# Up projections of two MLPs: all 16 column pairs by seven products, the first two of each run ahead of the rest

## The chip, the cores and the metric

The kernel runs on one core of a Trainium2 chip. The metric is the device time of one execution in microseconds. The profile is of one execution; its stretches are in us from the start of the span.

## The reference

Two transformer blocks in a row on one sequence of 1024 tokens of width 1024, in fp32. Each ends in an MLP with a squared ReLU; in between lie a retention and sliding-window block and a block with forgetting attention, whose v projection (512 columns) is also touched.

```python
# block 1, the end
h = rmsnorm(x, pre_mlp_norm)
u = square(relu(h @ w_up))                  # w_up 1024 x 4096
x = x + rmsnorm(u @ w_down, post_mlp_norm)
# block 2
h = x @ w_in_2                              # u, q, k, v, forget logits
...
x = layer_norm(ALPHA * x + mix, ln1_g, ln1_b)
hid = square(relu(x @ w_mlp1))              # 1024 x 4096
x = layer_norm(ALPHA * x + hid @ w_mlp2, ln2_g, ln2_b)
```

## The kernel before

Every engine has a program of its own, written out by hand; semaphores named by `up(...)` and waited for by `ok(...)` order them. An fp32 product is three float32r matmuls (`mm3`, lines 643 to 645): each operand is kept as a high part (`hi`, made by a copy on ScalarE) and a low part (`lo`, the rest, by a subtraction on VectorE).

**Pieces.** Most weights come in pieces of 128 x 1024. SyncE (SP) fetches a piece to one of three `raw` buffers, ScalarE writes `whi`, VectorE `wlo` (`split`, lines 1143 and 1740), in five slots. `Feed` says where in its program each engine splits which piece: `piece` takes the next, `ahead(n)` splits up to n, `done` splits on. A split stands in its engine's order like any other instruction.

**The MLP.** `up_order` is the front: 6 of the 32 column blocks of `w_up` (`NSTD`) are multiplied in the standard way, a `half_product` being 8 x 3 matmuls of 128 x 512 for one half of the tokens. The first five do their first half while the last token tiles of the norm are still on the way: after each, TensorE turns one more tile (`transposes`, line 704), which ScalarE copies (`hi`) and VectorE subtracts (`lo`). The norm's stages are `Pipeline`s; `rest` is what is left of one when the front starts, and each engine pushes it once per turn (on ScalarE and VectorE ahead of the turn's splits). Then VectorE and ScalarE make sums of the quarters of the hidden tokens (`sums_of_h`: T1 to T4, 128 x 2048 each, with high and low parts) and those of the first pair's weights.

The other 26 blocks go as 13 pairs by a Strassen-Winograd scheme (`strassen`): a pair of column blocks against two halves of the tokens is seven products of 4 x 3 matmuls, in three PSUM chains: `a` (A11 with both halves of the features: P1, then the block C11), `b` and `c`, with weight sums s13, s24 and a22 (`weight_sums`, `weights_*`) made on VectorE and ScalarE one pair ahead, from a fetch of 1 MB (`fetch_pair`, `rawp`). VectorE adds P1 to the other chains' banks (r12, r22, r21), ScalarE applies ReLU and square, VectorE forms four sums of the blocks of u (`sums_of_u`), and SP stores blocks and sums to DRAM (`ud`). For the three standard pairs SP fetches the blocks back and VectorE forms the sums (`sums_of_std`). The down projection (seven phases of eight steps) reads all of it back.

**The v projection** of block 2 runs over token tiles in two column halves, `token_product` with 256 columns, from pieces of 512 rows x 256 columns.

Of the kernel before, what the change touches and what calls it, by code (L numbers as in the profile page):

```python
# [6 lines left out]
F32 = mybir.dt.float32  # L7
# [8 lines left out]
NT = 8  # L16
# [4 lines left out]
NPIECES = 102  # L21
CAT = 88
NSTD = 6
NSTART = 5
NPAIRS = 16 - NSTD // 2
# [5 lines left out]
def constants():  # L31
# [248 lines left out]

def rows_group(feed, row_product, name, ks, spec, after=None, between=nothing):
# [129 lines left out]
def build(nc, I, out, sg, cd, yd, xd, ud):  # L411
    with ExitStack() as ctx:
        return programs(nc, ctx, I, out, sg, cd, yd, xd, ud)


def programs(nc, ctx, I, out, sg, cd, yd, xd, ud):
# [19 lines left out]
    def split_pair(name):  # L436
# [78 lines left out]
    a1h, a1l = ([at(f"a1{n}{i}", o, [128, 1024], F32R) for i, o in enumerate(os)] for n, os in (("h", (FO + 44, WO)), ("l", (FO + 48, WO + 20))))  # L515
    s13h, s13l = ([at(f"s13{n}{i}", o, [128, 1024], F32R) for i, o in enumerate(os)]
                  for n, os in (("h", (FO + 52, WO + 4)), ("l", (FO + 56, WO + 24))))
    s24h, s24l = ([at(f"s24{n}{i}", o, [128, 1024], F32R) for i, o in enumerate(os)]
                  for n, os in (("h", (FO + 60, WO + 8)), ("l", (FO + 64, WO + 28))))
    a22h, a22l = ([at(f"a22{n}{i}", o, [128, 512], F32R) for i, o in enumerate(os)]  # L520
                  for n, os in (("h", (FO + 68, WO + 12)), ("l", (FO + 70, WO + 32))))
# [5 lines left out]
    r22, p1 = (at(n, HO + o, [128, 512]) for n, o in (("r22", 10), ("p1", 14)))  # L527
    us = [at(f"us{i}", HO + o, [128, 512]) for i, o in enumerate((34, 38, 42, 46))]
    fstd = [*f11, f21, f22]

    xu = [at("xu0", WO + 36, [128, 2, 512]), at("xu1", RO + 8, [128, 2, 512])]
# [76 lines left out]
    def v_tiles(vh, t):  # L608

        if vh:  # L610
            return [(vrest[:, 2:6, t, :], 0, 4)]
        return [(v01[:, :, 128 * t:128 * t + 128], 0, 2), (vrest[:, 0:2, t, :], 2, 2)]
# [2519 lines left out]
```

## Time and profile before

| | |
|---|---|
| runs | 2556.26 us median of 3 (2555.17 to 2556.28) |
| the profiled execution | 2556.62 us, span 2554.8 us |
| TensorE busy | 98% of the span, 12072 matmuls, granted clock 0.999 |
| VectorE, ScalarE, GpSimd busy | 58%, 41%, 7% |
| DMA | 347.6 MB, mean 136 GB/s |

Shares are means over stages; they tell which engine to look at, not what a change is worth. Matmuls are pipelined, so that the time of one in the rows is longer than the distance between two. An idle time stands in brackets behind the instruction that ended it, with the engine that released it.

### The profile page before, as it was taken

The page shows a single profiled execution, that of the slowest core. Times are in us where ns is not written, and L with a number is a line of the kernel's source. Part 1 is how long each engine was busy: PE and PEld are TensorE (multiplying, and loading weights), DVE is VectorE, ACT ScalarE, POOL GpSimd, SP SyncE. Part 2 cuts the span into 40 slices and gives each one's busy share as a digit, 9 for nine tenths or more (in the row PEclk, how much of TensorE's full clock was granted, in tenths as well). Part 3 has the DMA queues.
Part 4 walks back from the last instruction along what each step waited for, and adds up shares of the span by engine and source line. Part 5 has one row for each costly group of instructions (what it writes and reads, how often), then busy time and mean ns, then how long its engine had stood idle before and what let it go on. Part 6 is the DMA issues. An engine that isn't in the chain of part 4 may idle for free.

```text
span 2554.8 us, 30682 instructions
## 1 busy us (share of the span) xinstructions
PE 2510.1 (98%) x12072; PEld 2080.0 (81%) x12072; DVE 1474.2 (58%) x2153; ACT 1056.8 (41%) x1698; POOL 189.9 (7%) x173
## 2 busy tenths in 40 slices
PE   7999999999999999999999999999999999999998
PEld 6777888888888788888888887876788888888886
DVE  4345223223533777766664754358768676576668
ACT  4344322222322544444434542358526444444433
POOL 0000000000020300000000110145111000000000
PEclk9999999999999999999999999999999999999999
DMA  4121211111422426547875542101313364588554
GB/s 166 66 75 66 75 42 40 36 34 59 156 83 74 149 77 220 188 158 262 307 252 188 181 158 65 34 20 41 112 53 128 142 228 140 178 320 326 186 190 168
DMA packets 129679, 347.59 MB, mean 136 GB/s; under 512 B 13152, under 2 KB 13408, under 8 KB 129408
## 3 DMA queue, kind: packets, MB, share of 16 engines
q1 hardware_dynamic: 129536, 345.63, 38.7%
q8 instruction: 96, 1.57, 0.2%
q14 instruction: 47, 0.39, 0.0%
HBM read 256.91 MB, written 85.52 MB: 134 GB/s over the span
## 4 chain that ended last, share of the span: by engine, by line
PE 90%; DVE 5%; issue 2%; ACT 1%; DMA 1%; POOL 1%; SPq 0%; DVEq 0%; ACTq 0%; POOLq 0%
PE bank L643 28%; PE bank L645 28%; PE bank L644 28%; DVE PAl L2407 1%; DVE st L2402 1%; PE bank L704 1%; POOL accX L2588 1%; PE bank L754 1%; PE bank L821 1%; PE bank L1070 1%; PE bank L831 0%; PE bank L825 0%; PE bank L789 0%; ACT PAh L1680 0%; DVE wlo L1740 0%
## 5 line engine op out<-in xcount | busy, mean ns | idle before, releaser
L1740 DVE TENSOR_TENSOR wlo<-raw,whi 128x1024 fp32r<-128x1024 f32 x102 | 125.2, 1234 | 253.3 <-ACT whi L1143 252.7
L643 PE MATMUL bank<-hhi,whi 128*128 128x512 f32 x608 | 249.2, 410 | 1.7 <-DVE hlo L1765 1.7
L645 PE MATMUL bank<-hhi,wlo 128*128 128x512 f32 x608 | 238.8, 393 | 0.0
L644 PE MATMUL bank<-hlo,whi 128*128 128x512 f32 x608 | 238.7, 393 | 0.0
L1143 ACT ACTIVATE whi<-raw 128x1024 fp32r<-128x1024 f32 x102 | 106.6, 1054 | 102.2 <-PE bank L645 86.2
L643 PEld LDWEIGHTS bank<-hhi,whi 128*128 128x128 f32 x608 | 115.0, 189 | 29.4 <-issue 6.7
L645 PEld LDWEIGHTS bank<-hhi,wlo 128*128 128x128 f32 x608 | 114.8, 189 | 25.3
L644 PEld LDWEIGHTS bank<-hlo,whi 128*128 128x128 f32 x608 | 115.1, 189 | 22.5
L1448 ACT ACTIVATE r<-r 128x512 f32<-128x512 f32 x78 | 49.0, 629 | 134.1 <-DVE r L2225 97.6
L643 PE MATMUL bank<-yhi,whi 128*128 128x512 f32 x192 | 74.9, 390 | 0.0
L645 PE MATMUL bank<-yhi,wlo 128*128 128x512 f32 x192 | 74.7, 389 | 0.0
L644 PE MATMUL bank<-ylo,whi 128*128 128x512 f32 x192 | 74.7, 389 | 0.0
L643 PE MATMUL bank<-whi,hhi 128*128 128x256 f32 x256 | 74.2, 290 | 0.0
L645 PE MATMUL bank<-whi,hlo 128*128 128x256 f32 x256 | 72.4, 283 | 0.0
L644 PE MATMUL bank<-wlo,hhi 128*128 128x256 f32 x256 | 72.4, 283 | 0.0
L643 PE MATMUL bank<-uw0bh,uw0ah 128*128 128x512 f32 x176 | 68.5, 389 | 0.0
L645 PE MATMUL bank<-uw0bh,uw0al 128*128 128x512 f32 x176 | 68.5, 389 | 0.0
L644 PE MATMUL bank<-uw0bl,uw0ah 128*128 128x512 f32 x176 | 68.5, 389 | 0.0
L643 PE MATMUL bank<-uw1bh,uw1ah 128*128 128x512 f32 x176 | 68.5, 389 | 0.0
L644 PE MATMUL bank<-uw1bl,uw1ah 128*128 128x512 f32 x176 | 68.5, 389 | 0.0
L645 PE MATMUL bank<-uw1bh,uw1al 128*128 128x512 f32 x176 | 68.5, 389 | 0.0
L2597 POOL TENSOR_TENSOR accX<-accX,acc 128x1024 f32<-128x1024 f32 x8 | 20.1, 2514 | 604.6 <-DVE acc L2284 604.6
(477 smaller groups left out, 7183.3 us busy)
## 6 DMA issues: line engine op xcount, KB each, us to landing
ra<-ud_d SPq DMA_DIRECT2D x112, 512.0 KB, 4.5
raw<-wp_d SPq DMA_DIRECT2D x102, 512.0 KB, 3.6
rbh<-wp_d SPq DMA_DIRECT2D x64, 512.0 KB, 5.3
rawp<-wp_d SPq DMA_DIRECT2D x26, 1024.0 KB, 5.8
ud_d<-us SPq DMA_DIRECT2D x104, 256.0 KB, 5.6
rbw<-wp_d SPq DMA_DIRECT2D x48, 512.0 KB, 3.6
ud_d<-f SPq DMA_DIRECT2D x76, 256.0 KB, 2.0
rbx<-wp_d SPq DMA_DIRECT2D x32, 512.0 KB, 7.6
```

The costliest lines, as they stand in the source:

```text
L643: e.matmul(P, sh, mh, start=first, stop=False, skip_group_check=more)
L644: e.matmul(P, sh, ml, start=False, stop=False, skip_group_check=more)
L645: return e.matmul(P, sl, mh, start=False, stop=last, skip_group_check=more)
L704: i = e.transpose(P[:, 128 * j:128 * j + 128], src[:, 128 * k:128 * k + 128], ident[:, :])
L754: i = e.matmul(P[:, 256 * (m % 2) + j0:256 * (m % 2) + 256], qs[64 * g:64 * g + 64, m, 128 * n:128 * n + 128], ks[64 * g:64 * g + 64, 128 ...
L821: x = e.matmul(P[:, 0:256], ss[n % 2][:, :], rv[i][:, n, :], start=True, stop=n == 0)
L1070: x = e.transpose(P[:, 128 * ii:128 * ii + 128], Pu[u % 2][ii][:, 128 * k:128 * k + 128], ident[:, :])
L1143: e.activation(whi[n % SLOTS][:, :], raw[n % RAWS][:, :], ACT.Copy).then_inc(*up("whi", n))
L1448: e.activation(r[:, :], r[:, :], ACT.Relu).then_inc(*up("relu", tag, name, p))
L1740: e.tensor_tensor(out=wlo[n % SLOTS][:, :], in0=raw[n % RAWS][:, :], in1=whi[n % SLOTS][:, :].bitcast(F32), op=ALU.subtract).then_inc(*up( ...
L2402: e.tensor_reduce(st[:, m:m + 1], psum[:, b:b + w], AXIS.X, ALU.min).then_inc(*up("mn", u, ii))
L2407: e.tensor_tensor(out=PAl[n % 3][:, c], in0=bank_of("pt", n)[:, c], in1=PAh[n % 3][:, c].bitcast(F32), op=ALU.subtract).then_inc(*free("pt ...
```

## The change

- Front: no standard products. For each of 16 pairs (`NPAIRS`) TensorE does `first` (P1: 4 x 3 matmuls, tokens 0 to 511) and `second` (4 x 3 more on the same bank: C11), staggered: f(0) f(1), then in turn f(j+1) s(j-1). Their weights come as 16 pieces per MLP instead of 6.
- ScalarE copies P1 out of the bank and makes C11; SP stores both (`fd`, `ud`). In the pairs SP fetches them back (`fetch_first`, `xu`).
- The pairs have five products each, in the order b, c, b, c, b; their weight sums are kept three times instead of twice.
- Banks 4 to 7 are for the front's products, 0 to 3 for the norm's transposes; a transpose stands behind each turn's products, as before behind each half-product.
- `sums_of_h` is spread over the turns of the front in another order; what SP does in the pairs and at their end is reordered; the sums of the three standard pairs are gone.
- v projection: one pass of 512 columns (`token_wide`) instead of two of 256.

```diff
-NPIECES = 102
-CAT = 88
-NSTD = 6
-NSTART = 5
-NPAIRS = 16 - NSTD // 2
+NPIECES = 122
+CAT = 98
+NPAIRS = 16
...
+def token_wide(feed, wide_product, name, spec):
+    ns = [feed.piece("V", name, k) for k in range(4)]
+    for t in range(NT):
+        wide_product(ns, t, spec)
+        if t == 7:
+            for n in ns:
+                feed.done(n)
+        yield
...
-def up_order(feed, half_product, name, specs, rest, side, lead=False):
-    feature_major_start(feed, half_product, name, specs[:NSTART], rest, side, lead, 4)
-    for m in range(NSTART, NSTD):
-        for _ in feature_major(feed, half_product, name, m, specs[m]):
+def up_order(feed, name, first, second, rest, side, lead=True, more=2):
+    ns = []
+    feed.held = True
+    for j in range(NPAIRS):
+        if lead and next(rest, "end") == "end":
             next(side, None)
+        for p in (0, 1) if j == 0 else range(j + 1, min(j + 2, NPAIRS)):
+            ns.append(feed.piece("F", name, 2 * p))
+            feed.ahead(min(feed.cur + more, ns[0] + SLOTS) if j < 2 else feed.cur + more)
+            first(ns[p], p)
+        for p in range(max(j - 1, 0), j if j < NPAIRS - 1 else NPAIRS):
+            second(ns[p], p)
+            feed.done(ns[p])
+        if not lead:
+            next(rest, None)
+    feed.held = False
+    run(rest)
+    run(side)
...
+    s13h, s13l, s24h, s24l, a22h, a22l = ([at(f"{n}{i}", o + kb, [128, w], F32R) for i, o in enumerate((FO + 52, WO, WO + 20))]
+                                          for n, kb, w in (("s13h", 0, 1024), ("s13l", 4, 1024), ("s24h", 8, 1024), ("s24l", 12, 1024),
+                                                           ("a22h", 16, 512), ("a22l", 18, 512)))
...
-            up_order(feed, half_product, up_name, [(("up" + tag, m), hi, lo, None if m else ready) for m in range(NSTD)], rest, iter(()))
+            first_banks = {}
+            def first(n, p):
+                wh, wl = whi[n % SLOTS], wlo[n % SLOTS]
+                P, free = ring.open("sa" + tag, p, 0, bank=4 + p % 4)
+                first_banks[p] = tally.banks[("sa" + tag, p, 0)]
+                e.wait_ge(*ok("wlo", n))
+                e.wait_ge(*free)
+                if p == 0:
+                    e.wait_ge(*ok(*ready(0)))
+                for k in range(4):
+                    c = slice(128 * k, 128 * k + 128)
+                    i = mm3(P[:, :], wh[:, c], wl[:, c], hi[:, k, 0:512], lo[:, k, 0:512], k == 0, k == 3)
+                i.then_inc(*ring.full("sa" + tag, p, 0))
+            def second(n, p):
+                wh, wl = whi[n % SLOTS], wlo[n % SLOTS]
+                P, free = ring.open("sa" + tag, p, 1, bank=first_banks[p])
+                e.wait_ge(*free)
+                for k in range(4, 8):
+                    c = slice(128 * k, 128 * k + 128)
+                    i = mm3(P[:, :], wh[:, c], wl[:, c], hi[:, k, 0:512], lo[:, k, 0:512], False, k == 7, True)
+                i.then_inc(*ring.full("sa" + tag, p, 1))
+            ring.turn(range(4))
+            up_order(feed, up_name, first, second, rest, iter(()), lead=False)
+            ring.turn(range(8))
...
-                e.wait_ge(*ok("a1l", tag, p))
-                product("a", 0, a1h[b], a1l[b], 0, *part(0, 0))
                 e.wait_ge(*ok("a1l", tag, "s24", p))
                 if p == 0:
                     e.wait_ge(*ok("Tl", tag, 1))
                 product("b", 0, s24h[b], s24l[b], 0, *total(1))
-                product("a", 1, a1h[b], a1l[b], 512, *part(4, 0))
                 e.wait_ge(*ok("a1l", tag, "s13", p))
+                if p == 0:
+                    e.wait_ge(*ok("Tl", tag, 0))
+                product("c", 0, s13h[b], s13l[b], 0, *total(0))
                 if p == 0:
                     e.wait_ge(*ok("Tl", tag, 2))
                 product("b", 1, s13h[b], s13l[b], 512, *total(2))
-                if p == 0:
-                    e.wait_ge(*ok("Tl", tag, 0))
-                product("c", 0, s13h[b], s13l[b], 0, *total(0))
+                product("c", 1, s24h[b], s24l[b], 512, lambda k: hi[:, 4 + k, 512:1024], lambda k: lo[:, 4 + k, 512:1024])
                 e.wait_ge(*ok("a1l", tag, "a22", p))
                 if p == 0:
                     e.wait_ge(*ok("Tl", tag, 3))
                 product("b", 2, a22h[b], a22l[b], 0, *total(3))
-                product("c", 1, s24h[b], s24l[b], 512, *part(4, 512))
...
+            def first(n, p):
+                e.wait_ge(*ok("full", "sa" + tag, p, 0))
+                if p > 1:
+                    e.wait_ge(*ok("uo", tag, "p1", p - 2))
+                e.activation(p1s[p % 2][:, :], bank_of("sa" + tag, p, 0)[:, :], ACT.Copy).then_inc(*free("sa" + tag, p, 0))
+            def second(n, p):
+                e.wait_ge(*ok("full", "sa" + tag, p, 1))
+                if p:
+                    e.wait_ge(*ok("usq", tag, "11", p - 1))
+                e.activation(r11[:, :], bank_of("sa" + tag, p, 1)[:, :], ACT.Relu).then_inc(*free("sa" + tag, p, 1))
+                e.wait_ge(*ok("free", "sa" + tag, p, 1))
+                if p > 1:
+                    e.wait_ge(*ok("uo", tag, "11", p - 2))
+                e.activation(f11[p % 2][:, :], r11[:, :], ACT.Square).then_inc(*up("usq", tag, "11", p))
...
-                    weights_s13(p + 1)
+                    weights_a22(p + 1)
                 else:
                     u_high(0)
                     u_high(1)
-                squared_11(p)
+                if p:
+                    squared("21", p - 1, r21, f21)
                 if more:
                     weights_s24(p + 1)
-                else:
+                    weights_s13(p + 1)
+                squared("22", p, r22, f22)
+                if not more:
                     w_high(0)
-                squared("22", p, r22, f22)
+                squared("12", p, r12[p % 2], r12[p % 2])
...
                 e.wait_ge(*ok("Ts", tag, "a", 1))
                 sum_step(1, T2, part(lo, 4, 512), ALU.add, "s")
+                sum_low(0)
+                yield
                 e.wait_ge(*ok("Ts", tag, "s", 1))
                 sum_step(3, part(hi, 4, 0), T2, ALU.subtract, "a")
-                yield
-                e.wait_ge(*ok("Ts", tag, "a", 3))
+                weight_sums(0)
+                yield
                 sum_low(1)
+                weights_a22(0)
                 sum_step(2, part(hi, 4, 512), part(hi, 0, 512), ALU.subtract, "a")
                 yield
-                weight_sums(0)
-                yield
-                weights_a(0)
-                yield
                 sum_step(2, part(lo, 4, 512), part(lo, 0, 512), ALU.subtract, "b")
-                yield
                 e.wait_ge(*ok("Ts", tag, "b", 2))
                 sum_step(2, T3, fTh[2][:, :, :], ALU.add, "s")
                 yield
-                sum_step(3, T4, part(lo, 4, 0), ALU.add, "s")
-                yield
-                sum_low(0)
-                yield
                 weights_s24(0)
                 weights_s13(0)
                 yield
+                e.wait_ge(*ok("Ts", tag, "a", 3))
+                sum_step(3, T4, part(lo, 4, 0), ALU.add, "s")
                 sum_low(2)
+                yield
+                yield
+                sum_low(3)
                 yield
...
+            def block_21(p):
+                e.wait_ge(*ok("full", "sb" + tag, p, 2))
+                e.tensor_tensor(out=r21[:, :], in0=bank_of("sb" + tag, p, 2)[:, :], in1=xu[p % 2][:, 0, :], op=ALU.add).then_inc(
+                    *free("sb" + tag, p, 2))
+                tally.alias(("c21", tag, p), ("free", "sb" + tag, p, 2))
             def strassen(p):
                 more = p + 1 < NPAIRS
                 pb, pc = (lambda n, x=x: bank_of("s" + x + tag, p, n)[:, :] for x in "bc")
+                p1, r = xu[p % 2][:, 0, :], r12[p % 2]
                 if p:
-                    finish_12(p - 1)
-                    if more:
-                        weight_sums(p + 1)
-                        weights_a(p + 1)
+                    block_21(p - 1)
+                if more:
+                    weight_sums(p + 1)
+                    weights_a22(p + 1)
+                else:
+                    u_low(0)
+                    u_low(1)
                 e.wait_ge(*ok("full", "sb" + tag, p, 0))
-                e.wait_ge(*ok("free", "sa" + tag, p, 0))
+                e.wait_ge(*ok(f"xu{p % 2}", tag, p))
                 if p > 1:
                     e.wait_ge(*ok("uo", tag, "12", p - 2))
-                e.tensor_tensor(out=r12[p % 2][:, :], in0=pb(0), in1=p1[:, :], op=ALU.add).then_inc(*free("sb" + tag, p, 0))
-                if p == 0:
-                    sum_low(3)
-                    weight_sums(1)
-                else:
+                e.tensor_tensor(out=r[:, :], in0=pb(0), in1=p1, op=ALU.add).then_inc(*free("sb" + tag, p, 0))
+                if p:
                     sums_of_u(p - 1)
-                if more and p:
-                    weights_s13(p + 1)
-                e.wait_ge(*ok("full", "sb" + tag, p, 1))
-                e.tensor_tensor(out=r22[:, :], in0=pb(1), in1=p1[:, :], op=ALU.add).then_inc(*free("sb" + tag, p, 1))
-                if p == 0:
-                    weights_a(1)
-                    weights_s13(1)
+                e.wait_ge(*ok("full", "sc" + tag, p, 0))
+                if p:
+                    e.wait_ge(*ok("usq", tag, "22", p - 1))
+                e.tensor_tensor(out=r22[:, :], in0=pc(0), in1=p1, op=ALU.add).then_inc(*free("sc" + tag, p, 0))
                 if more:
                     weights_s24(p + 1)
+                e.wait_ge(*ok("full", "sb" + tag, p, 1))
+                e.wait_ge(*ok("free", "sc" + tag, p, 0))
+                e.tensor_tensor(out=r22[:, :], in0=pb(1), in1=r22[:, :], op=ALU.add).then_inc(*free("sb" + tag, p, 1))
+                tally.alias(("c22", tag, p), ("free", "sb" + tag, p, 1))
+                if more:
+                    weights_s13(p + 1)
                 else:
                     w_sum(0)
-                    u_low(0)
-                    u_low(1)
-                e.wait_ge(*ok("full", "sc" + tag, p, 0))
-                e.wait_ge(*ok("free", "sb" + tag, p, 1))
-                e.tensor_tensor(out=r22[:, :], in0=pc(0), in1=r22[:, :], op=ALU.add).then_inc(*free("sc" + tag, p, 0))
-                tally.alias(("c22", tag, p), ("free", "sc" + tag, p, 0))
-                if 2 <= p < 5:
-                    sums_of_std(p - 2)
+                e.wait_ge(*ok("full", "sc" + tag, p, 1))
+                e.wait_ge(*ok("free", "sb" + tag, p, 0))
+                e.tensor_tensor(out=r[:, :], in0=pc(1), in1=r[:, :], op=ALU.add).then_inc(*free("sc" + tag, p, 1))
+                tally.alias(("c12", tag, p), ("free", "sc" + tag, p, 1))
                 if not more:
                     w_low(0)
-                e.wait_ge(*ok("full", "sb" + tag, p, 2))
-                e.tensor_tensor(out=r21[:, :], in0=pb(2), in1=p1[:, :], op=ALU.add).then_inc(*free("sb" + tag, p, 2))
-                tally.alias(("c21", tag, p), ("free", "sb" + tag, p, 2))
...
+            up_order(feed, up_name, nothing, nothing, rest, sums_of_h())
             for p in range(NPAIRS):
                 strassen(p)
+            block_21(last)
...
+            def first(n, p):
+                e.wait_ge(*ok("free", "sa" + tag, p, 0))
+                e.dma_start(fd[p], p1s[p % 2][:, :]).then_inc(*up(("uo21", "uo22")[p % 2], tag, "p1", p, by=16))
...
+            def second(n, p):
+                u_out(f"uoa{p % 2}", ("11", p), A21, p, f11[p % 2], "usq", tag, "11", p)
+            def fetch_first(p):
+                e.wait_ge(*ok("uo", tag, "p1", p))
+                e.wait_ge(*ok("uo", tag, "11", p))
+                e.wait_ge(*(ok("us", tag, S3, p - 2) if p > 1 else ok("full", norm, 7, 1)))
+                e.dma_start(xu[p % 2][:, 0, :], fd[p]).then_inc(*up(f"xu{p % 2}", tag, p, 0, by=16))
+                e.dma_start(xu[p % 2][:, 1, :], ud[A21, p]).then_inc(*up(f"xu{p % 2}", tag, p, by=16))
...
+            def first_pairs():
+                for _ in range(5):
+                    yield
+                fetch_first(0)
+                fetch_first(1)
+                yield
+                for _ in range(3):
                     yield
                 fetch_pair(1)
                 yield
-            up_order(feed, half_product, up_name, [std_out(m) for m in range(NSTD)], then_pair(), second_pair(), lead=True)
+            up_order(feed, up_name, first, second, then_pair(), first_pairs(), more=0)
             for p in range(NPAIRS):
                 if p:
...
                     pair_out("21", p - 1)
                 if p + 2 < NPAIRS:
                     fetch_pair(p + 2)
-                elif p == last:
-                    e.wait_ge(*ok("a1l", tag, "a22", p))
-                    e.wait_ge(*ok("ws", tag, 4, p))
...
+                elif p < last:
+                    e.wait_ge(*ok("a1l", tag, "a22", last))
+                    e.wait_ge(*ok("ws", tag, 4, last))
                     for s in range(3):
                         fetch_u(s)
+                else:
                     fetch_w(0)
+                if p:
+                    sums_out(p - 1, (0, S1), (2, S3))
+                    if p < last:
+                        fetch_first(p + 1)
+                    sums_out(p - 1, (1, S2), (3, S4))
+                if p == last:
                     fetch_w(1)
-                if p:
-                    pair_out("12", p - 1)
-                    sums_out(p - 1)
-                if 2 <= p < 5:
-                    std_sums_out(p - 2)
-                if 1 <= p < 4:
-                    std_again(p - 1)
-            fetch_w(2)
-            pair_out("22", last)
+                    fetch_w(2)
+                    fetch_u(3)
+                    fetch_w(3)
+                pair_out("22", p)
+                pair_out("12", p)
             pair_out("21", last)
-            pair_out("12", last)
-            sums_out(last)
+            sums_out(last, (0, S1), (2, S3), (1, S2), (3, S4))
```

## Rows read from the trace of the kernel before

**Rows 1.** Busy time by stage: stretch, length, five engines, granted clock, DMA share, GB/s.
```profile
870.80:942.40 71.60, 69.31 (x322) 57.47 (x322) 59.56 (x53) 38.13 (x57) 5.28 (x3) 1.00 0.31 107
942.40:1190.20 247.80, 247.80 (x1094) 204.96 (x1093) 167.53 (x226) 116.31 (x169) 0.00 (x0) 1.00 0.53 181
```
**Rows 2.** Timeline of TensorE, last pair of the first MLP: start, duration, instruction.
```profile
1171.14 0.39 PE L643 MATMUL bank<-h2hi,a1h 128*128 128x512 f32 x1
...
1190.18 0.39 PE L643 MATMUL bank<-uw0bh,uw0ah 128*128 128x512 f32 x1
```
**Rows 3.** Timeline of TensorE, front of the first MLP.
```profile
870.84 0.41 PE L643 MATMUL bank<-h2hi,whi 128*128 128x512 f32 x1
...
876.33 1.03 PE L704 MATMUL bank<-ident,hs 128*128 128x128 f32 x8
877.12 0.47 PE L643 MATMUL bank<-h2hi,whi 128*128 128x512 f32 x1
...
886.01 0.50 PE L643 MATMUL bank<-h2hi,whi 128*128 128x512 f32 x1 [2.29 <-DVE wlo L1740]
```
**Rows 4.** Timeline of VectorE at the same place.
```profile
872.20 1.22 DVE L1740 TENSOR_TENSOR wlo<-raw,whi 128x1024 fp32r<-128x1024 f32 x1 [0.47 <-ACT whi L1143]
...
883.55 2.41 DVE L1740 TENSOR_TENSOR wlo<-raw,whi 128x1024 fp32r<-128x1024 f32 x1
```
**Rows 5.** Timeline of TensorE, front of the second MLP.
```profile
1924.21 0.47 PE L643 MATMUL bank<-zhi,whi 128*128 128x512 f32 x1
...
1936.91 0.47 PE L643 MATMUL bank<-zhi,whi 128*128 128x512 f32 x1
...
1942.49 1.03 PE L704 MATMUL bank<-ident,lx 128*128 128x128 f32 x8
```
**Rows 6.** Timeline of VectorE, front of the second MLP.
```profile
1935.51 1.23 DVE L1740 TENSOR_TENSOR wlo<-raw,whi 128x1024 fp32r<-128x1024 f32 x1 [1.09 <-ACT whi L1143]
...
1946.14 1.23 DVE L1740 TENSOR_TENSOR wlo<-raw,whi 128x1024 fp32r<-128x1024 f32 x1 [1.10 <-ACT whi L1143]
1947.90 2.29 DVE L2045 TENSOR_TENSOR T1hf<-zlo 128x2048 f32<-128x2048 f32 x1 [0.54 <-DMA xd_d<-accX]
```
**Rows 7.** Timeline of VectorE, the first sums of the hidden tokens, first MLP.
```profile
900.62 2.29 DVE L2045 TENSOR_TENSOR T1hf<-h2lo 128x2048 f32<-128x2048 f32 x1
902.83 2.28 DVE L2045 TENSOR_TENSOR T1lf<-h2hi 128x2048 f32<-128x2048 f32 x1
```
**Rows 8.** Timeline of VectorE, weight sums and low parts in a late pair.
```profile
1152.90 0.68 DVE L2057 TENSOR_TENSOR s13f<-rawp 128x512 f32<-128x512 f32 x1
1153.50 0.69 DVE L2058 TENSOR_TENSOR s13f<-rawp 128x512 f32<-128x512 f32 x1
...
1155.43 1.22 DVE L2067 TENSOR_TENSOR a1l<-rawp,a1h 128x1024 fp32r<-128x1024 f32 x1
1156.57 0.68 DVE L2069 TENSOR_TENSOR a22l<-rawp,a22h 128x512 fp32r<-128x512 f32 x1
```
**Rows 9.** DMA: rawp's landing over all 26; issues from 960 to 1170.
```profile
DMA to landing us min/median/max: 4.8/5.8/8.2
...
xu<-ud_d SPq DMA_DIRECT2D x12, 256.0 KB, 4.2
```
**Rows 10.** Matmuls of the v projection with whi: count, ns, first and last start.
```profile
L643 PE MATMUL bank<-whi,yhi x128: 278/283/283, 1640.0 to 1685.8; 128*128 128x256 f32 x128
```
**Rows 11.** Timeline of ScalarE, VectorE and TensorE where the v projection ends.
```profile
1686.31 0.38 ACT L1645 ACTIVATE vrest<-bank 128x256 fp32r<-128x256 f32 x1 [2.49 <-PE bank L645]
...
1686.73 0.43 DVE L2364 TENSOR_TENSOR vrest<-bank,vrest 128x256 fp32r<-128x256 f32 x1 [2.45 <-ACT vrest L1645]
...
1687.25 0.30 PE L1057 MATMUL bank<-KH,QS 128*128 128x128 f32 x1 [0.98 <-issue]
```
**Rows 12.** Timeline of SP and VectorE at the last pair of the first MLP.
```profile
1176.77 1.77 SPq L2861 DMA_DIRECT2D rbx<-wp_d  x4
...
1186.83 1.21 DVE L2177 TENSOR_TENSOR uw0bl<-Tw,uw0bh 128x1024 fp32r<-128x1024 f32 x1
```

More of the change, by code:

```diff
@@ L1433, in weights_a, with weights_a22 @@
+            def weights_a22(p):
+                b, rawp = p % 3, rawp1 if p else rawp0
+                e.wait_ge(*ok("rawp", tag, p))
+                e.wait_ge(*(ok("pair" + tag, p - 3) if p > 2 else ok("piece", end - 1) if p else ok("full", norm, 7, 1)))
                 e.activation(a22h[b][:, :], rawp[:, 1, 512:1024], ACT.Copy).then_inc(*up("a1h", tag, "a22", p))
             def weights_s13(p):
-                b = p % 2
+                b = p % 3
                 e.wait_ge(*ok("ws", tag, 3, p))
@@ L1549, in sums_of_h @@
                 yield
-                e.wait_ge(*ok("a1l", tag, "a22", 0))
+                yield
                 sum_high(3)
                 yield
-            side = sums_of_h()
-            up_order(feed, half_product, up_name, [std_product(m) for m in range(NSTD)], rest, side, lead=True)
-            run(side)
+            up_order(feed, up_name, first, second, rest, sums_of_h())
             for p in range(NPAIRS):
@@ L1560, in mlp @@
             w_high(1)
-            squared("12", last, r12[last % 2], r12[last % 2])
             for i in range(STEPS_DOWN):
@@ L2052, in weight_sums @@
             def weight_sums(p):
-                b, rawp = p % 2, rawp1 if p else rawp0
+                b, rawp = p % 3, rawp1 if p else rawp0
                 s13, s24 = f13[b], f24[b]
                 e.wait_ge(*ok("rawp", tag, p))
-                e.wait_ge(*(ok("pair" + tag, p - 2) if p > 1 else ok("piece", first - 1) if p else ok("full", norm, 7, 1)))
+                e.wait_ge(*(ok("pair" + tag, p - 3) if p > 2 else ok("piece", end - 1) if p else ok("full", norm, 7, 1)))
                 e.tensor_tensor(out=s13[:, 0:512], in0=rawp[:, 1, 0:512], in1=rawp[:, 1, 512:1024], op=ALU.add).then_inc(*up("ws", tag, 1, p))
@@ L2243, in mlp @@
-            up_order(feed, half_product, up_name, [None] * NSTD, rest, side, lead=True)
-            run(side)
+            up_order(feed, up_name, nothing, nothing, rest, sums_of_h())
             for p in range(NPAIRS):
                 strassen(p)
+            block_21(last)
             w_sum(1)
-            finish_12(last)
             w_low(1)
@@ L2789, in mlp @@
         def mlp(tag, up_name, rest, i, norm, early, late):
[L2790 to L2791 removed]
+            end = feed.cur + NPAIRS
+            feed.cap = end - RAWS
             last = NPAIRS - 1
@@ L2833, in fetch_pair @@
                 elif p:
-                    e.wait_ge(*ok("wlo", first - 1))
+                    e.wait_ge(*ok("wlo", end - 1))
                 else:
@@ L2970, in sync_program @@
         feed.cap = CAT
-        for vh in range(2):
-            run(token_major(feed, nothing, "v_2", 256 * vh, None))
+        run(token_wide(feed, nothing, "v_2", None))
         def duplicates(t):
```

226 lines of the change are left out of this document (67 added, 159 removed), and 2 rows, old and new, of the table CHAINS.

## Prediction

> **What bounds the kernel now.** I read the busy time by stage first [rows 1]. In the seven-product stage of the first MLP TensorE is busy for all of 247.8 us, VectorE for 167.5, ScalarE for 116. So a matmul taken out there is worth its full pitch, until VectorE can't follow. The front ahead of it (the standard projections beside the norm's last transposes) has TensorE busy for 69.3 of 71.6 us, VectorE for 59.6. Second, the pitch: the last pair of the first MLP has 84 matmuls from 1171.14 to 1190.18 [rows 2], 0.2267 us each; the "busy" 0.39 us of a matmul is its pipelined length and no cost. Third, TensorE's timeline in both fronts [rows 3, 5], for the matmul that had to wait: at 886.01, 2.29 us, for the VectorE half of a weight split. Fourth, VectorE's timeline at the same place [rows 4, 6]: how late are the splits? That view decides this case.
>
> Names: f(p) and s(p) are the two halves of a pair's first product (12 matmuls each, 2.72 us); T4 to T7 are the transposes of the norm's last token tiles, 0.79 us each (876.33 to 877.12 in [rows 3]); piece p is the weight piece of pair p in the new front.
>
> **Matmuls removed.** Up projection of one MLP before: 6 x 48 + 13 x 84 = 1380. After: 16 x 24 in the front and 16 x 60 in the pairs = 1344. So 36 fewer each, 72 x 0.2267 = 16.3 us for both. If nothing else moved, this would be the gain.
>
> **The weight piece that is late.** Before, each piece in the front feeds a whole half-product of 24 matmuls, 5.44 us, with a transpose behind it. Now f(0) and f(1) run back to back, then T4, and f(2) stands right behind. So the third piece is wanted after 24 matmuls and T4; before it was wanted after 48 and two T. Nothing brings its split forward: on ScalarE and VectorE it stands behind the same push of the norm's pipeline, and the two splits made ahead at the end of the output projection are unchanged.
>
> First MLP: f(0) starts at 870.84 [rows 3]. Piece 1 is split from 872.20 to 873.42 [rows 4], f(1) wants it at 873.56: just in time. f(2) is reached at 877.1. VectorE writes that piece's low part from 883.55 to 885.96 [rows 4] (2.41 us; the piece before took 1.22). So f(2) starts at 886.01 and TensorE stands for 8.9 us instead of 2.3. Compare at this moment: before has 1332 matmuls, T6 and T7 left up to the down projection, after has 1320 and T5, T6, T7. Gain 12 x 0.2267 - 0.79 = 1.9 us, not 8.2.
>
> Second MLP: f(0) at 1924.21 [rows 5], f(2) reached at about 1930.5; its low part is written from 1935.51 to 1936.74 [rows 6], so f(2) starts at 1936.8 after a stall of about 6 us where there was none. Before, the third unit starts at 1936.91 with 1332 matmuls and T7 left; after, 1320 with T6 and T7. Gain 0.1 + 2.72 - 0.79 = 2.0 us.
>
> **VectorE in the rest of the front.** Fourteen splits now fall into it (four before) at 1.2 us. The ten sums of the hidden tokens and their four low parts are unchanged, with a step of 2.2 us (900.62 to 902.83 [rows 7]; 2.3 where one depends on the last). One turn of the front is two halves, 5.44 us; the plan has two sums and a split in most turns, 4.5 to 4.8 + 1.2 = about 5.8 us. It starts with a lead, since a piece is split two turns ahead. First MLP: T7 ends at 904.7, the sums start some 3 us later, and walking turn by turn the smallest lead is 0.4 us (piece 12): no stall. Second: T7 comes at 1948.5. Before it came at 1942.49, the split behind it started at 1946.14 and the sums at 1947.90 [rows 5, 6]; the same distances put the first sum at 1953.9, and the leads run 0.65, 0.5, 0.3, then -0.15, -0.7, -0.2 (pieces 9 to 11). About 1.0 us of stall; bounds 0 and 2.5 (six turns at the 0.4 us by which 5.8 is over 5.44). Gain of the second MLP: 1.0 us. ScalarE needs at most 4.7 us per turn and stays behind it.
>
> **The pairs.** 60 matmuls are 13.6 us (19.0 before). VectorE per pair: the weight sums 2.53 us (1152.90 to 1155.43), two 1024-wide low parts at 1.14 (1155.43 to 1156.57) [rows 8], a 512-wide one, five bank additions at 0.60, the four sums of u, 2.53 like the weight sums; the third 1024-wide low part is gone. Sum 10.9 of 13.6 us, so it fits. The order decides more than the sum: from the start of a pair, the last bank of the pair before (0.2 to 0.8), weight sums to 3.3, a22 to 3.9, r12 to 4.5, sums of u to 7.1, then the first addition to r22, which frees the bank at 7.75. The fourth product wants that bank at 8.17. Its weight load goes some 0.2 us ahead, so some 0.2 us is left: cost 0, bounds 0 and whatever VectorE is late. The fetch of the next pair's raw weights is issued at 4.0 and wanted at 14.4, 10.4 us; it lands in 4.8 to 8.2 [rows 9], so it is hidden. So are P1 and C11 fetched back from DRAM (256 KB took 4.2 us [rows 9], 11 us are there) and their stores in the front (two per turn). SP's order adds no wait: each store waits for a result that is earlier in the pair than the fetch behind it. Traffic per pair is 3.25 MB in 13.6 us, 239 GB/s, where the stage shows 181 at a DMA share of 0.53.
>
> **Into the down projection.** Before: the first fetch of down weights at 1176.77, their low part written from 1186.83 to 1188.04 [rows 12], the first product at 1190.18 [rows 2]: 2.1 us of lead. After: the first product of the last pair frees T2 2.7 us into 13.6 (before 5.4 into 19.0), so the lead shrinks by 2.7 us; the fetch no longer stands with four in a row but with two, and VectorE has less ahead of it. I get 12.9 to 13.1 against 13.6. Cost 0, bounds 0 and 1.4 each MLP.
>
> **The v projection.** 384 matmuls of 256 columns become 192 of 512. The 256-wide ones run three in 0.3606 us (128 triples, first at 1640.0, last at 1685.8 [rows 10]), 46.1 us in all; 192 x 0.2267 = 43.5. Gain 2.5 us. All four pieces are split a product earlier, and the evacuations have 5.4 us a tile. The last tile is now two copies and two subtractions of 128 and 384 columns; before, the 256-wide ones took 0.38 and 0.43 [rows 11] and attention started 0.98 us late behind them. A 384-wide one isn't in these rows; between 256 and 512 wide I take 0.49 and 0.56, so the chain is 0.6 us longer (bounds 0.3 and 1.0). Net 1.9.
>
> The trace has 120 ns a matmul at 256 columns and 227 at 512. The Trainium skill ("TensorE: Matmul & The Clock Gate", Back-to-back issue gap) gives N/2.4 + 2.5 ns back to back, 109 and 216. By that page (an estimate) joining columns would be worth 192 x 2.6 ns = 0.5 us instead of 2.5, and the whole change 2.8. The rows differ from it at both widths, so I go by the rows and give that time no chance.
>
> **Sum.** 1.9 + 1.0 + 1.9 = 4.8 us. The profiled execution took 2556.62 (span 2554.8), 0.36 above the median of the runs, 2556.26. 2556.62 - 4.8 = 2551.8, and for a median **2551.6 us**, 0.18% less. About 0.2% (5.1 us) is what a measurement of this kernel can tell from no change, so the forecast stands right at the line.
>
> **Rivals.**
> (a) The late split doesn't bite: ScalarE and VectorE reach piece 2 some 6 to 9 us earlier. For it: their queues lose waits on TensorE. Against: up to that split they wait for the norm's chain and GpSimd's additions, which are unchanged. Time 2556.3 - 16.3 - 1.9 = 2538.
> (b) VectorE keeps falling behind: the leads of 0.2 to 0.5 us above (front, bank of the fourth product, entry to the down projection) are used up in several places, 2 to 6 us in all. For it: these leads are smaller than one 512-wide operation. Against: VectorE's durations repeat within 0.01 us. Time 2553.5 to 2558.
> (c) Slower: the fourth product waits in every pair for r22's first addition. 30 pairs have it (the first of each MLP has less ahead of it), so x us late costs 30x; from x = 0.33 the kernel is slower by over 0.2%. At x = 0.5 it takes 2566.6. For it: VectorE at 80% of a pair, the chain of nine operations from the last bank to that addition, raw weights that land late would push all of it. Against: 2 us idle at the pair's end, 2 us or more on the fetch.
>
> **How the numbers follow.** Forecast 0.57, with its own range 2549.5 to 2553.5 (the bounds of the v tail, the front's stall and the entries); (a) 0.08; (b) 0.22; (c) 0.13, two of it mild. Under 2551.1 lie half of the forecast and all of (a): faster 0.37. Over 2561.4 lies most of (c): slower 0.11. The same 0.52. The range 2546 to 2560 leaves out (a) and the worse part of (c).
>
> **What would show it.** In the profile after: the longest waits of TensorE are two, of about 9 and 6 us, each a first product of an up pair for VectorE's low part of its weights, right behind T4 and T5; the pair's period is 13.6 us with no wait of TensorE in it; the stage of the pairs is 217.8 us; a few waits under 1 us in the second front; v takes 43.5 us. Wrong it is if those two waits are shorter than 5 us (then a), if the period is over 13.8 us (c), or if the first down product waits over 1 us (b).

## The result and the profile after

The kernel after takes 2562.40 us (median of 10 runs, 2559.47 to 2563.95) against 2556.27 of before (10 runs, 2555.09 to 2558.69): 6.1 us more, ratio 1.0021, 95% interval 1.0011 to 1.0031. Forecast were 2551.6, in a range up to 2560.0. Its profiled execution took 2562.21 us (span 2560.4).

The first instruction of each stage on TensorE, in both traces, shows where the time went. A difference is the length of a stage after, less that of before:

| stage ends with | before | after | difference of the stage | forecast |
|---|---|---|---|---|
| first product of the first MLP | 870.84 | 868.93 | -1.9 | 0 |
| its first down product | 1190.18 | 1188.82 | +0.6 | -1.9 |
| its third down step | 1201.06 | 1201.59 | +1.9 | 0 |
| end of the first down projection | 1498.45 | 1499.16 | +0.2 | 0 |
| attention | 1687.25 | 1686.01 | -1.9 | -1.9 |
| first product of the second MLP | 1924.21 | 1922.95 | 0.0 | 0 |
| its first down product | 2240.11 | 2240.84 | +2.0 | -1.0 |
| its third down step | 2250.99 | 2254.42 | +2.7 | 0 |
| last matmul | 2545.65 | 2551.18 | +2.1 | 0 |

The first line is taken as spread and not as the change's: in the profiled runs below the same point lies anywhere from 868.9 to 870.7. Before has one trace, so this isn't shown.

Busy time by stage of the kernel after (columns as in [rows 1]): front and pairs of the first MLP, then of the second.
```profile
868.90:971.00 102.10, 93.55 (x418) 77.34 (x417) 71.55 (x63) 59.68 (x90) 5.23 (x3) 0.95 0.55 187
971.00:1188.80 217.80, 217.76 (x961) 180.07 (x959) 173.23 (x248) 101.49 (x144) 0.00 (x0) 1.00 0.71 246
1922.90:2023.00 100.10, 93.99 (x412) 76.18 (x411) 64.78 (x56) 60.28 (x83) 4.75 (x2) 0.97 0.57 201
2023.00:2240.80 217.80, 217.72 (x961) 180.03 (x959) 173.22 (x249) 101.52 (x144) 0.00 (x0) 1.00 0.71 246
```
The pairs are without a gap: 217.8 us in both, as forecast. The fronts are not, and their column of the granted clock says 0.95 and 0.97, where [rows 1] has 1.00. TensorE's timeline in the first front, kernel after, answers to [rows 3]:
```profile
874.43 1.03 PE L730 MATMUL bank<-ident,hs 128*128 128x128 f32 x8
884.02 0.80 PE L656 MATMUL bank<-h2hi,whi 128*128 128x512 f32 x1 [8.55 <-DVE wlo L1750]
884.62 0.63 PE L657 MATMUL bank<-h2lo,whi 128*128 128x512 f32 x1
...
889.31 0.44 PE L656 MATMUL bank<-h2hi,whi 128*128 128x512 f32 x1
889.59 0.40 PE L657 MATMUL bank<-h2lo,whi 128*128 128x512 f32 x1
```
f(2) stands where it was forecast, at 886.01 less the 1.9 us of the earlier start. But the matmuls behind the wait step by 0.427 us (884.62 to 889.31 are eleven steps) and are 0.63 long. The same place in windows of 3 us (the column behind the five engines is the granted clock):
```profile
877.00:880.00 3.00, 0.00 (x0) 0.00 (x0) 2.70 (x4) 2.41 (x6) 0.56 (x1) 0.86 0.43 175
880.00:883.00 3.00, 0.00 (x0) 0.00 (x0) 3.00 (x4) 2.77 (x4) 2.35 (x1) 0.50 0.00 0
...
886.00:889.00 3.00, 3.00 (x9) 2.35 (x8) 0.92 (x1) 0.44 (x2) 0.00 (x0) 0.50 0.71 234
889.00:892.00 3.00, 3.00 (x14) 2.46 (x13) 0.00 (x0) 0.00 (x0) 0.00 (x0) 0.93 0.00 0
```
While TensorE stood, the clock fell to 0.50, that is from 2.4 to 1.2 GHz, and stayed there for 5 us of the products. The thirteen steps from 884.02 to 889.59 take 5.57 us where 13 x 0.2267 are 2.95: 2.6 us on top of the wait. VectorE's split at this place, after, answers to [rows 4]: two low parts back to back, the first of them again stretched beside GpSimd's addition.
```profile
881.57 3.53 DVE L1750 TENSOR_TENSOR wlo<-raw,whi 128x1024 fp32r<-128x1024 f32 x2
```
The second front, TensorE after, answers to [rows 5]:
```profile
1929.27 1.25 PE L730 MATMUL bank<-ident,lx 128*128 128x128 f32 x8 [0.59 <-DVE zlo L1775]
1935.52 0.80 PE L656 MATMUL bank<-zhi,whi 128*128 128x512 f32 x1 [5.00 <-DVE wlo L1750]
1936.11 0.63 PE L657 MATMUL bank<-zlo,whi 128*128 128x512 f32 x1
...
1940.77 0.39 PE L656 MATMUL bank<-zhi,whi 128*128 128x512 f32 x1
...
1977.88 0.39 PE L658 MATMUL bank<-zhi,wlo 128*128 128x512 f32 x1
1978.38 0.50 PE L656 MATMUL bank<-zhi,whi 128*128 128x512 f32 x1
```
Again f(2) stands at the forecast's 1936.8 less 1.3, when VectorE has written the low part (below, answering to [rows 6]), and again twelve steps, to 1940.77, take 5.25 us instead of 2.72: 2.5 us. A transpose waits 0.59 us for a bank; it costs nothing here, since f(2) behind it waits longer. The last two rows, 0.50 us apart instead of 0.23, are the first of three small waits for VectorE (pieces 9 to 11).
```profile
1934.24 1.23 DVE L1750 TENSOR_TENSOR wlo<-raw,whi 128x1024 fp32r<-128x1024 f32 x1 [1.09 <-ACT whi L1188]
```
In the pairs, the first matmuls of the last two of the first MLP, which answer to [rows 2], are 13.6 us apart:
```profile
1161.40 0.39 PE L656 MATMUL bank<-T2h,s24h 128*128 128x512 f32 x1
...
1175.00 0.39 PE L656 MATMUL bank<-T2h,s24h 128*128 128x512 f32 x1
```

The other loss is behind the pairs. The first down product comes at 1188.82, 0.06 us after its low part (VectorE, answers to [rows 12]): the lead is used up, and 0.2 us more are lost (0.3 in the second MLP).
```profile
1187.54 1.23 DVE L2172 TENSOR_TENSOR uw0bl<-Tw,uw0bh 128x1024 fp32r<-128x1024 f32 x1 [0.53 <-ACT uw0bh L1516]
```
The large waits are at the third step of the down projections. TensorE, then ScalarE, then SP, kernel after:
```profile
1201.59 0.50 PE L656 MATMUL bank<-uw2bh,uw2ah 128*128 128x512 f32 x1 [1.58 <-DVE uw2bl L2172]
2254.42 0.56 PE L656 MATMUL bank<-uw2bh,uw2ah 128*128 128x512 f32 x1 [2.40 <-DVE uw2bl L2172]
```
```profile
1198.08 1.06 ACT L1505 ACTIVATE uw2ah<-ra 128x1024 fp32r<-128x1024 f32 x1 [5.45 <-DMA ud_d<-r]
2250.91 1.06 ACT L1505 ACTIVATE uw2ah<-ra 128x1024 fp32r<-128x1024 f32 x1 [6.25 <-DMA ud_d<-r]
```
```profile
1182.49 2.56 SPq L2841 DMA_DIRECT2D rbx<-wp_d  x4
1185.15 0.42 SPq L2827 DMA_DIRECT2D ra<-ud_d  x1
1185.61 0.96 SPq L2841 DMA_DIRECT2D rbx<-wp_d  x2
1186.62 0.43 SPq L2783 DMA_DIRECT2D ud_d<-f  x1
1188.72 0.33 SPq L2783 DMA_DIRECT2D ud_d<-r  x1
```
The third step's operands lie where the last A12 block (`r`) lay, so ScalarE waits for that block's store. It is issued in time, at 1188.72, but behind 3.5 MB of fetches, and lands after 9.3 us, where before it took 2.0. DMA rows of that one issue, first kernel after, then before (KB, us to landing):
```profile
ud_d<-r SPq DMA_DIRECT2D x1, 256.0 KB, 9.3
```
```profile
ud_d<-r SPq DMA_DIRECT2D x1, 256.0 KB, 2.0
```
In the second MLP it is 10.1 against 2.6, the wait 2.40, and eight matmuls follow at half the clock (1.5 us of the last line of the table).

The v projection came out as forecast; its matmuls after answer to [rows 10], 64 of 512 columns in place of 128 of 256, and attention's first row, behind the two wider copies, to [rows 11].
```profile
L656 PE MATMUL bank<-whi,yhi x64: 388/390/390, 1640.7 to 1683.6; 128*128 128x512 f32 x64
```
```profile
1686.01 0.30 PE L1102 MATMUL bank<-KH,QS 128*128 128x128 f32 x1 [1.58 <-issue]
```
The idle time ahead of attention is 0.6 us longer, as worked out.

### The profile page after: what moved, and what is told of

It is laid out like the page before. It is cut to its first block, busy times and chain, and to the rows that moved or that the text cites. A ratio compares the mean times of both kernels' runs of the same rounds, so it can differ in the third digit from the quotient of the medians.

```text
span 2560.4 us, 30519 instructions
## 1 busy us (share of the span) xinstructions
PE 2498.8 (98%) x11808; PEld 2060.6 (80%) x11808; DVE 1511.3 (59%) x2211; ACT 1069.7 (42%) x1708; POOL 189.7 (7%) x173
## 4 chain that ended last, share of the span: by engine, by line
PE 86%; DVE 7%; issue 3%; DMA 2%; ACT 2%; POOL 1%; SPq 0%; DVEq 0%; ACTq 0%; POOLq 0%
PE bank L656 27%; PE bank L658 26%; PE bank L657 26%; DVE PAl L2393 1%; DVE st L2388 1%; DMA ud_d<-r 1%; PE bank L730 1%; POOL accX L2574 1%; DVE wlo L1750 1%; PE bank L1115 1%; PE bank L780 1%; PE bank L847 1%; PE bank L857 0%; PE bank L851 0%; PE bank L815 0%
## 5 line engine op out<-in xcount | busy, mean ns | idle before, releaser
L1750 DVE TENSOR_TENSOR wlo<-raw,whi 128x1024 fp32r<-128x1024 f32 x122 | 149.5, 1232 | 255.5 <-ACT whi L1188 254.8
L1188 ACT ACTIVATE whi<-raw 128x1024 fp32r<-128x1024 f32 x122 | 127.6, 1053 | 111.7 <-PE bank L658 86.2
L1486 ACT ACTIVATE r<-r 128x512 f32<-128x512 f32 x96 | 60.6, 632 | 190.4 <-DVE r L2220 133.1
L656 PE MATMUL bank<-uw2bh,uw2ah 128*128 128x512 f32 x160 | 63.1, 394 | 4.0 <-DVE uw2bl L2172 4.0
```

Of the source, the lines that this page charges most:

```text
L656: e.matmul(P, sh, mh, start=first, stop=False, skip_group_check=more)
L1188: e.activation(whi[n % SLOTS][:, :], raw[n % RAWS][:, :], ACT.Copy).then_inc(*up("whi", n))
L1486: e.activation(r[:, :], r[:, :], ACT.Relu).then_inc(*up("relu", tag, name, p))
L1750: e.tensor_tensor(out=wlo[n % SLOTS][:, :], in0=raw[n % RAWS][:, :], in1=whi[n % SLOTS][:, :].bitcast(F32), op=ALU.subtract).then_inc(*up( ...
```

## Experiments

All compare with the kernel before, run on the same chip; its medians there are 2556.8 to 2557.0. "After" is 2562.40, which was measured beside a before of 2556.27, so a difference to after is good to some 0.7 us. An experiment has 5 to 11 runs, and its trace is of one of them.

**1. The store ahead of the fetches.**
```diff
     if p == last:
         fetch_w(1)
         fetch_w(2)
-        fetch_u(3)
-        fetch_w(3)
     pair_out("22", p)
     pair_out("12", p)
+fetch_u(3)
+fetch_w(3)
 pair_out("21", last)
```


> Only the order of SyncE at the end of each MLP's pairs is changed: the fetches for the fourth step of the down projection (512 KB of u, 1 MB of weights) are issued behind the store of the last A12 block instead of ahead of it. In the changed kernel that store takes 9.4 us in the first MLP and 10.2 in the second to land (2.5 to 2.7 before), ScalarE's high part of the third step's u waits for it, and TensorE stands 1.9 and 2.7 us at the third step, the second time with 3.4 us at the lower clock behind it. Theory (the store stands in a full DMA queue): the store lands in under 6 us, the third step then waits for VectorE's last sum of u at most, under 0.4 us, and the clock stays up there; gain 1.5 + 2.3 + 1.5 = 5.3 us, 2557 us. Rival (VectorE's own order is what is late: its second weight sum waits for a fetch, and the sums of u stand behind it): the store lands early, but the third step still waits 1.5 us or more; 2561 to 2562.

Measured: 2557.56 us, 4.8 less than after, ratio to before 1.0001 (0.9992 to 1.0010). The store lands after 5.4 us (9.3 and 10.1 in after, 2.0 and 2.6 in before), and what releases ScalarE is now VectorE's last sum of u:
```profile
1196.14 1.06 ACT L1505 ACTIVATE uw2ah<-ra 128x1024 fp32r<-128x1024 f32 x1 [3.96 <-DVE us L2138]
```
From the first to the third step it is 11.3 us in both MLPs (after 12.8 and 13.6, before 10.9), and no half clock follows. The theory holds; the rival's share is the 0.4 us that is left.

**2. Pieces 2 and 3 split ahead of the norm's push.**
```diff
 feed.held = True
+if lead and more:
+    feed.ahead(feed.cur + 4)
 for j in range(NPAIRS):
```


> Only the splits of the pieces 2 and 3 of each front are moved: ScalarE and VectorE make them ahead of the norm's push instead of behind it. Theory (the third piece is split late, and the stall brings the clock down): in the first MLP the 8.6 us stall goes and with it the 12 matmuls at 0.427 us instead of 0.227 (2.4 us); the norm's next transpose comes up to 1.3 us late behind the two splits; about 9.7 us gained. In the second MLP 5.0 + 2.2 us go, the transpose comes some 3 us late; about 4. In all 13 to 14 us, near 2549. Rival (the front is bound by VectorE, whose sums of the hidden tokens can't start before the norm's end): the stall comes back later in the front as waits for splits, half or more of it; 2555 or more.

Measured: 2553.68, 8.7 less than after, ratio 0.9985 (0.9976 to 0.9993): between the two. The rival is not what took the rest: the long waits that are left stand at the same f(2) (TensorE's waits, first front), since another push lies ahead of this place, at the end of the output projection (experiment 6 moves a split ahead of that one too).
```profile
PE bank L658 <- DVE wlo L1752: 3.2, 1, 3.2
```
It was 8.6; in the second front 1.7 is left of 5.0. The clock still fell behind both, for 3.4 us each.

**3. The two stalls filled with matmuls whose result is thrown away.**
```diff
+if p == 2:
+    e.wait_ge(*free)
+    wq = whi[(n - 1) % SLOTS]
+    for _ in range(36 if tag == "a" else 21):
+        e.matmul(P[:, :], wq[:, 0:128], hi[:, 0, 0:512], start=True, stop=True)
 e.wait_ge(*ok("wlo", n))
```


> Adds work that computes nothing: while TensorE would stand for the third piece's low part, it multiplies 36 times (first MLP) and 21 times (second) into the bank of that product, which the product then starts over. The stall itself is as long as before, only filled (36 x 0.227 = 8.2 us of 8.8, 21 x 0.227 = 4.8 of 5.0). Theory (the idle stretch lets the granted clock fall to half, and that is a price of its own): the granted clock stays at full in both fronts, the 12 matmuls behind each stall take 0.227 instead of 0.427 us, and the kernel gains 2.4 + 2.2 = 4.6 us, 2557.8. Rival (those matmuls are slow for another reason, the splits and fetches beside them): no gain, 2562.4.

Measured: 2559.90 (2555.88 to 2566.32), ratio 1.0008 (1.0000 to 1.0017), 2.5 less than after, about halfway between theory and rival. The trace decides. TensorE's timeline and the first front by windows:
```profile
877.11 8.42 PE L937 MATMUL bank<-h2hi,whi 128*128 128x512 f32 x36
885.93 0.50 PE L656 MATMUL bank<-h2hi,whi 128*128 128x512 f32 x1 [0.41 <-DVE wlo L1755]
```
```profile
870.70:970.40 99.70, 99.29 (x453) 82.13 (x453) 71.64 (x63) 59.70 (x90) 5.33 (x3) 1.00 0.55 192
```
f(2) comes as late as before, but the clock stays at 1.00 and the front takes 99.7 us instead of 102.1; the second 98.0 instead of 100.0. That is 4.4 of the theory's 4.6 us, and the rival is out. They don't all reach the end: in the profiled run, the slowest of the eleven, the first down product of the second MLP waits 1.1 us, and the third step 3.1 and 2.9 us, the first time with 6.8 us at half the clock behind it.

**4. Experiments 1 and 2 together.** Both diffs.

> The order of SyncE's fetches of the first and the early splits of the second together. Theory: the two places lie 290 us apart and add up: 5.3 + 13.5 us, near 2543.5, 0.5% under the kernel before. Rival (the front's gain is given back at its end by VectorE): 2550 to 2557.

Measured: 2549.68, ratio 0.9969 (0.9958 to 0.9981), 12.7 less than after; 4.8 and 8.7 make 13.5, so the two places add up, to within 0.8 us. Of the 6.2 us by which it misses 2543.5, 4.8 are what experiment 2 was short of and 0.5 what experiment 1 was. The time alone lies beside the rival's 2550; against the rival speaks the trace, where f(2) still waits 3.2 and 1.7 us and no wait behind it in the fronts is over 0.5 us.

**5. The order of the front.**
```diff
-feed.done(n, 2 if after else SLOTS)
+feed.done(n, feed.deep if after else SLOTS)
...
 feed = Feed(split)
+feed.deep = 3
...
-if lead and next(rest, "end") == "end":
+if lead and (j or not more) and next(rest, "end") == "end":
     next(side, None)
...
+if lead and more and not j and next(rest, "end") == "end":
+    next(side, None)
...
-ring.turn(range(4))
+ring.turn((2, 3, 0, 1))
```
and the diff of experiment 1. `deep` is 2 where it isn't set, which is everywhere but on ScalarE and VectorE.

> Four orders on the changed kernel: SyncE's fetches behind the store (as in the first experiment); a third split ahead at the end of both output projections instead of two; in the first turn ScalarE and VectorE split pieces 2 and 3 and ScalarE copies the first two P1 ahead of the norm's push; the norm's transposes in the front start with banks 2 and 3. Theory (the two waits, their clock and the third step are all that the change lost; what is left in the earlier run is the push that still stood ahead of the splits, ScalarE's late copy of the first P1, and a transpose that waits for the bank of the one before): 5.0 us as in the first experiment, 8.6 + 2.4 us in the first front, 5.0 + 0.6 + 2.2 in the second, 2562.4 - 23.8 = 2539 (to 2542), 0.7% under the kernel before. Rival (the front is bound by VectorE, the sums of the hidden tokens end no earlier): some 5 us come back as waits for splits late in the fronts, 2545 or more.

Measured: 2541.84 (2541.08 to 2543.28), ratio 0.9945 (0.9931 to 0.9958): 14.9 us under before, 20.6 under after. Front and pairs of both MLPs, columns as above, and TensorE's waits in the first front:
```profile
869.00:962.40 93.40, 91.36 (x417) 75.26 (x417) 70.47 (x63) 59.57 (x90) 5.28 (x3) 1.00 0.58 204
962.40:1180.30 217.90, 217.77 (x961) 179.99 (x959) 173.10 (x249) 101.56 (x144) 0.00 (x0) 1.00 0.71 246
1913.00:2005.80 92.80, 91.56 (x411) 74.15 (x410) 64.58 (x56) 60.32 (x83) 4.79 (x2) 1.00 0.61 216
2005.80:2223.70 217.90, 217.78 (x961) 179.99 (x959) 173.14 (x249) 101.47 (x144) 0.00 (x0) 1.00 0.71 246
```
```profile
PE bank L658 <- ACT r L1464: 1.4, 1, 1.4
PE bank L732 <- DVE hs L2034: 0.7, 1, 0.7
```
No wait for a split is left in the first front, two of 0.4 us are in the second, the clock is 1.00 throughout, and the fronts are 8.6 and 7.2 us shorter than after. The rival's 5 us don't come back. Of the four orders, the fetches (experiment 1) and the third split (experiment 6) have runs of their own. The other two have none: 20.6 less 4.8 and 11.1 leaves 4.7 us for both together, if the parts add up.

**6. One number: three splits ahead instead of two.** The first part of experiment 5's diff (`deep`), alone.

> One number is changed in the changed kernel: ScalarE and VectorE split three pieces ahead at the end of both output projections instead of two. Theory (the third piece's split stands behind the norm's push): the third piece is ready some 2 us before it is wanted, both long waits go, and what is late next is the fourth piece in the first MLP (wanted at about 881.4, its low part at about 883) and ScalarE's copy of the first P1 in the second (ready at about 1934.7, wanted at 1932.8), some 2 us each; whether the clock falls there is open. Gain 9 + 5.3 = 14 us without a fall, 2548; with one in each, 2552. Rival (the wait just moves to the fourth piece in full): 6 us or more there, gain under 6 us, 2557 or more. The third step of the down projection stays as late as it was.

Measured: 2551.32, ratio 0.9981 (0.9972 to 0.9990), 11.1 less than after, near the theory's 2552 for a fall of the clock in each front. In the profiled run it fell in the first front only (3.4 us), and once more behind the third step of the second down projection (3.4 us). What is late next was named wrong. It is ScalarE's copy of the first P1 in the first MLP (TensorE, then ScalarE), and a transpose's bank in the second:
```profile
882.18 0.76 PE L656 MATMUL bank<-h2hi,whi 128*128 128x512 f32 x1 [3.22 <-ACT f L1456]
...
1924.96 1.25 PE L730 MATMUL bank<-ident,lx 128*128 128x128 f32 x8 [1.72 <-DVE zlo L1777]
```
```profile
881.53 0.60 ACT L1456 ACTIVATE f<-bank 128x512 f32<-128x512 f32 x1
```
s(0) adds to the bank that holds P1, and ScalarE copies P1 only behind the norm's push.

**7. Experiment 3 without the third step's noise.** The diffs of 1 and 3.

> The matmuls that compute nothing, 36 and 21 of them in the two stalls, once more, now with the fetches behind the store, so that the third step of the down projection, whose wait differed from run to run (3.1 and 2.9 us with the filled stalls, 1.9 and 2.7 without), doesn't blur the price of the clock. Theory: 2.4 + 2.1 us under the kernel that has the fetches behind the store alone (2557.6), as its two fronts show them: 2553.1, and no half clock in a front or behind the third step. Rival (filling the stalls costs elsewhere what the clock gives back, as its 2559.9 against 2557.8 expected may mean): 2555.5 or more.

Measured: 2553.42 (2552.57 to 2556.44), ratio 0.9987 (0.9978 to 0.9996): 4.1 us less than experiment 1. The price of the half clock behind the two stalls is thus seen in the time of the whole kernel too; 4.4 us were worked out from the fronts. In the profiled run, the slowest of the eleven, the first down product of the second MLP waits 1.0 us (0.1 in after), so part of the second front's gain is used up there.

## Why the prediction was wrong

**Matmuls removed, pairs, v:** right. 264 fewer matmuls (12072 to 11808), a period of 13.6 us with no wait in any of the 32 pairs, v 1.9 us shorter. Rival (c) has no place: the fourth product never waits.

**The late piece:** both f(2) stand where they were forecast, to 0.1 us, and VectorE's timeline was the view that decides. What failed is the sentence "Compare at this moment": behind the stall it counts every matmul at 0.2267 us. They step by 0.427 while the clock is at half: 2.6 us in the first front and 2.5 in the second (with the stalls filled the fronts were 2.4 and 2.0 shorter, experiment 3). The fronts of before don't show this, since TensorE never stood that long there. The start of the trace of before does: behind waits of 2.9 and 1.7 us thirteen matmuls of this size step by 0.427 us, although the column of the granted clock reads 1.00 there.
```profile
22.84 0.63 PE L644 MATMUL bank<-hlo,whi 128*128 128x512 f32 x1
23.27 0.63 PE L645 MATMUL bank<-hhi,wlo 128*128 128x512 f32 x1
```
So a stall forecast at 8.9 us called for a bound, and none was given. The Trainium skill has the rule ("TensorE: Matmul & The Clock Gate", HAM oscillation — how this bites in real kernels): a TensorE that waits long enough for data is throttled again, and the next block of work starts at the low clock. The trace agrees, with 0.50 in those windows; the page's start-to-start figure for 512 columns at 1.2 GHz (section Wait — 56ns, not 53.3ns?), 426.7 ns, is the 0.427 of the rows.

**Into the down projection:** "Cost 0, bounds 0 and 1.4 each MLP" is the other step that failed. It followed the lead to the first product (some 0.5 us of it were to be left; 0.2 to 0.3 us were lost instead) and stopped there. The cost came at the third: 1.9 and 2.7 us, and 1.5 us of half clock behind the second. The prediction's check of the new order, "SP's order adds no wait", looks at when SP can issue a transfer and not at when it lands: the fetches for the fourth step were moved ahead of the last A12 store, which is issued in time but lands late. The Trainium skill ("DMA: Bandwidth & Descriptors", Queues, rings and completion order) says that each DMA engine consumes its descriptors in ring order; the store's 9.3 us behind the fetches and 5.4 ahead of three of them agree. Whether it waited its turn or shared the bandwidth with them, no run separates.

**VectorE in the second front:** forecast 1.0 us at pieces 9 to 11, found 1.3 at just these; right. Not seen was that a transpose there starts on the banks of the one before it, which VectorE's `zlo`, behind ScalarE's copy, frees late; it costs nothing as long as the third piece is later still, and 1.7 us once that is in time (experiment 6).

**The sum.** -4.8 forecast, + 2.6 and 2.5 for the clock in the fronts, + 1.9, 2.7 and 1.5 at the third steps, + 0.3 for VectorE, + 0.2 in the first down projection and + 0.6 at the last step of the second (0.4 of it a longer wait for a low part, 1.16 us against 0.75) make +7.5. The profiled execution started the first MLP 1.9 us earlier, which leaves 5.6; its last matmul is 5.5 us later, and the medians differ by 6.1. The sum is good to some tenths: the waits at the first down products aren't in it. Of the rivals, (b) comes nearest, small leads used up in several places, and its figure was too low because it held no clock and no store.

The change was worth most of its matmuls after all: with four orders altered, 14.9 of the 16.3 + 1.9 us arrive (experiment 5).

## What to carry to other kernels

Price a forecast stall of TensorE as its length and the matmuls behind it at half the clock, and give the second a bound even where that stage of before never shows it; here the start of the trace had matmuls at that rate. The step between matmuls shows it also where the column of the granted clock does not. When a loop gets shorter, follow the lead past the first product behind it, to the first buffer that is used again: what that waits for can be a store, and a store behind large fetches can land late (9.3 us instead of 2.0 here). Where an engine splits weights and also serves a pipeline, the order of those two in its program decides which stage waits; a split moved up by one push was worth 11 us here.

## What the runs showed of the hardware

- A wait of 8.6 us was followed by 5 us at half the clock (10.2 us at half in all), and waits of 3.2 us by less (3.4 us in all in experiments 2 and 6, 6.8 in experiment 4), the waits of 1.7 us in the second fronts of experiments 2 and 4 by 3.4 us. In experiment 5, with waits of 1.4 us or less in the fronts, no stretch there is at half.
- The length of a wait alone doesn't tell whether the clock falls. At the third step of the second down projection, 2.40 us were followed by 3.4 us at half in the kernel after, but 2.42 us in experiment 2 and 2.89 us in experiment 3 by none. In the second front, 1.65 us were followed by 3.4 us at half in experiment 2, and 1.72 us in experiment 6 by none.
- It also fell without a long wait: at the beginning of attention 3.4 us at half in the profiled runs of experiments 1 and 7 (at 1707.27 and 1706.42), which made that stage 1.6 us longer (238.5 against 236.9), and not in the others, with the same waits of 0.4 to 0.9 us. Why in these runs isn't settled; it is part of the spread from run to run.
- VectorE's low part of a piece takes 1.22 us, and 2.4 beside an addition on GpSimd: in the kernel after, two in a row took 3.53 us with GpSimd at work from 880.53 to 882.88.
